# A hybrid trunk layer on eight cores: second norm inside the output projection, last norm inside a two-pass down projection, no barriers in between

### What does this kernel compute?

```python
D_MODEL, D_FF = 2048, 5632
def rmsnorm(x, g):
    y = x * lax.rsqrt(jnp.mean(x * x, axis=-1, keepdims=True) + EPS)
    return y * g

def conv_ffn(xm, p):                 # h: depthwise conv, width 3, over tokens
    h = xm @ p['w_up']
    ...
    a, b = jnp.split(h, 2, axis=-1)
    return (jax.nn.silu(a) * b) @ p['w_down']

def layer_forward(x, mod, p, ...):
    sh1, sc1, g1, sh2, sc2, g2 = mod
    xm = rmsnorm(x, p['norm_mix_g']) * (1.0 + sc1) + sh1
    ...                              # in-projection, SSM, attention
    merged = jax.nn.sigmoid(g_s) * (y_ssm @ p['w_ssm_o']) + jax.nn.sigmoid(g_a) * (o @ p['w_attn_o'])
    x = x + g1 * (merged @ p['w_out'])
    xm2 = rmsnorm(x, p['norm_ffn_g']) * (1.0 + sc2) + sh2
    x = x + g2 * conv_ffn(xm2, p)
    return x
y = rmsnorm(x, final_norm_g)
```

### What was edited?

The output projection adds into rows of x that stay in SBUF (`xrow`), squares each finished tile and sums it with a ones-matmul between its own matmuls, in banks 5 to 7. The norm's scale and shift follow at once, row by row, and the first two up blocks are multiplied with k outermost, as rows of xm2 appear. x1 is stored to HBM beside that. The down projection goes over its weights twice, once for each half of the tokens (640, as two tiles of 320), adds into x1 rows loaded back from HBM (`xr3`), sums squares between its matmuls, norms in place and stores y. The loads of x move to before and during the merge. All barriers from the merge on are gone, and `Norm`, phase G and phase J with them.

```diff
+        xrow = [Region(a, 1280).take(1280) for a in XROW]
         def pe_F(e):
 ...
-            e.wait_ge(s_fdve, NGL)
+                            if b == 0 and mi == 0 and src is z2src:
+                                e.wait_ge(s_fdve, NGL - 2 + ti)
 ...
+            def sums(i):
+                m, ti = mrg_t[i]
+                n = TB[ti][1]
+                e.wait_ge(s_fsq, i + 1)
+                e.matmul(bank(5 + ti)[:, :n], lhsT=ones_b, rhs=sq2s[i % 4][:, :n], start=(m == 0), stop=(m == 15)).then_inc(s_fps, 1)
+            for i, (m, ti) in enumerate(mrg_t):
 ...
+                if m == 0:
+                    e.wait_ge(s_fpool, NMG - 2 + ti)
+                if i >= 5:
+                    e.wait_ge(s_fdve, FO + 2 * (i - 4))
+                for k in range(16):
+                    ins = e.matmul(bank(i % 5)[:, :n], lhsT=wv[:, k, :], rhs=msrc[:, k, t0:t0 + n], start=(k == 0), stop=(k == 15))
+                ins.then_inc(s_fmm, 1)
+                if i >= 2:
+                    sums(i - 2)
         def act_F(e):
 ...
+                e.activation(out=sq2s[i % 4][:, :n], in_=xrow[m][:, t0:t0 + n], func=ACT.Square).then_inc(s_fsq, 1)
 ...
+                e.activation(out=r, in_=bank(5 + ti)[:, :n], func=ACT.Ln, scale=1.0 / D, bias=EPS).then_inc(s_frt, 1)
+                e.wait_ge(s_frt, 2 * ti + 1)
+                e.activation(out=r, in_=r, func=ACT.Exp, scale=-0.5).then_inc(s_frt, 1)
+            for k in range(16):
+                for ci, cols in enumerate((colsA, colsB)):
+                    e.wait_ge(s_fsc, 2 * k + ci + 1)
+                    e.activation(out=cols(xm2v[:, k, :]), in_=cols(tmp2[k % 2]), func=ACT.Identity, bias=sh2[:, k, ci:ci + 1]).then_inc(s_xm2, 1)
         def dve_F(e):
 ...
+                    e.scalar_tensor_tensor(out=cols(x), in0=cols(bank(i % 5)[:, :n]), scalar=g1[:, m, ci:ci + 1], in1=cols(x),
+                                           op0=ALU.mult, op1=ALU.add).then_inc(s_fdve, 1)
+            e.wait_ge(s_frt, 6)
+            for k in range(16):
+                if k >= 2:
+                    e.wait_ge(s_xm2, 2 * (k - 1))
+                for ci, cols in enumerate((colsA, colsB)):
+                    e.scalar_tensor_tensor(out=cols(tmp2[k % 2]), in0=cols(xrow[k]), scalar=a2v[:, k, ci:ci + 1], in1=cols(rstd2),
+                                           op0=ALU.mult, op1=ALU.mult).then_inc(s_fsc, 1)
         def sp_F(e):
 ...
+                p = j - NGL - nF
+                if p >= 0 and p % 8 == 0 and p // 8 < 11:
+                    xload(p // 8)
 ...
+            for m in range(11, 16):
+                xload(m)
+            for m in range(16):
+                e.wait_ge(s_fdve, FO + 6 * (m + 1))
+                e.dma_start(out=x1_T[m * 128:(m + 1) * 128, :], in_=xrow[m]).then_inc(s_x1s, 16)
         def pe_H(e):
+            w0 = [wuse(e, 16) for _ in range(2)]
+            for k in range(16):
+                e.wait_ge(s_xm2, 2 * (k + 1))
+                for h in range(2):
+                    for c0, c1 in ((0, 512), (512, 1024), (1024, NTOK)):
+                        ins = e.matmul(psbig[:, 2048 * h + c0:2048 * h + c1], lhsT=w0[h][:, k, :], rhs=xm2v[:, k, c0:c1], start=(k == 0), stop=(k == 15))
 ...
+        KD = [(0, 16), (16, 16), (32, 12)]
+        for i in range(32):
+            for b, (k0, nk) in enumerate(KD):
+                src = din["wdown"][i % 16][:, k0 * 128:(k0 + nk) * 128]
 ...
         def sp_I(e):
 ...
+                e.dma_start(out=xr3[:, grp(g), :], in_=x1w[:, grp(g), p * HP:(p + 1) * HP]).then_inc(s_ixl[g], 16)
+            def ystore(p, g):
+                e.wait_ge(s_isc, 16 * p + 4 * (g + 1))
+                e.dma_start(out=dout["yT"][:, grp(g), p * HP:(p + 1) * HP], in_=xr3[:, grp(g), :]).then_inc(s_iyl[g], 16)
 ...
         def pe_I(e):
+            for i in range(32):
+                p = i // 16
+                bs = [bank(bankI[(2 * i + t) % 6])[:, 0:320] for t in range(2)]
+                if i >= 3:
+                    e.wait_ge(s_idve, 4 * (i - 2))
+                elif i == 0:
+                    e.wait_ge(s_hdve, 13 * 43)
+                for b, (k0, nk) in enumerate(KD):
+                    wv = wuse(e, 16)
+                    late = i == 0 and b == 2
+                    for t in range(2):
+                        c0 = (2 * p + t) * 320
+                        for k in range(k0, k0 + nk - (1 if late else 0)):
+                            ins = e.matmul(bs[t], lhsT=wv[:, k - k0, :], rhs=act_res3[:, k, c0:c0 + 320], start=(k == 0), stop=(k == 43))
 ...
+                    if b == 0 and i:
+                        sums(i - 1)
+            sums(31)
         def dve_I(e):
 ...
+                        e.scalar_tensor_tensor(out=cols(x), in0=cols(ps), scalar=g2[:, m, ci:ci + 1], in1=cols(x),
+                                               op0=ALU.mult, op1=ALU.add).then_inc(s_idve, 1)
+                if m < 15:
+                    continue
+                e.wait_ge(s_irt, 4 * (p + 1))
+                for k in range(16):
+                    e.scalar_tensor_tensor(out=xr3[:, k, :], in0=xr3[:, k, :], scalar=gv[:, 2, k:k + 1], in1=rstd3,
+                                           op0=ALU.mult, op1=ALU.mult).then_inc(s_isc, 1)
```

More of the change, by code:

```diff
@@ L1382, in build @@
         s_fax = [sem("s_fax%d" % i) for i in range(nF)]
-        s_fst = [sem("s_fst%d" % i) for i in range(nF)]
+        XROW = [Q1 + 5120 + 1280 * i for i in range(5)] + [X0 + 5760] + [X0 + 13312, X0 + 14592] + [EX - 512 + 1280 * i for i in range(3)]
+        XROW += [Q1 + 1280 * i for i in range(4)] + [X0 + 8192]
+        xrow = [Region(a, 1280).take(1280) for a in XROW]
+        rn = Region(X0, 5760)
+        sq2s = [rn.take(480, BF16) for _ in range(4)]
+        rstd2 = rn.take(NTOK)
+        tmp2 = [rn.take(NTOK) for _ in range(2)]
+        s_fxr = [sem("s_fxr%d" % g) for g in range(4)]
+        s_x1s = sem("s_x1s")
+        s_fsq = sem("s_fsq")
+        s_fps = sem("s_fps")
+        s_frt = sem("s_frt")
+        s_fsc = sem("s_fsc")
+        s_xm2 = sem("s_xm2")
         glu_t = [(m, ti) for m in range(8) for ti in range(3)]
@@ L1388, in build, with dve_make_a2 @@
         FO = NGL + 2 * NMG
+        rh = Region(Q1, ARENA - Q1)
+        xm2_at = XM0
+        xm2v = Region(XM0, 10240).take(16 * NTOK, BF16).rearrange("p (k t) -> p k t", k=16)
+        act_res = rh.take(44 * NTOK, BF16)
+        act_res3 = act_res.rearrange("p (k t) -> p k t", k=44)
+        conv_at = rh.at
+        accs = [rh.take(NTOK), rh.take(NTOK)]
+        tls = [rh.take(160) for _ in range(2)]
+        trs = [rh.take(160) for _ in range(2)]
+        rk = Region(ARENA - 672, 672)
+        convw_f = rk.take(264)
+        convw = convw_f.rearrange("p (w c) -> p w c", w=3)
+        convb = rk.take(88)
+        bmL = rk.take(160)
+        bmR = rk.take(160)
+        s_hc = sem("s_hc")
+        def dve_make_a2(e):
+            e.wait_ge(s_modv, 96)
+            e.scalar_tensor_tensor(out=a2v, in0=modv3[:, 64:80, :], scalar=1.0, in1=gv[:, 1, :].unsqueeze(2).broadcast_to([128, 16, 2]),
+                                   op0=ALU.add, op1=ALU.mult).then_inc(s_a1, 1)
         def plan(src, n, done, value):
@@ L1453, in pe_F @@
                             T += 1
[L1454 to L1463, removed]
+            def sums(i):
[4 more added lines that the diff above has]
+            for i, (m, ti) in enumerate(mrg_t):
+                t0, n = TB[ti]
+                if ti == 0:
+                    wv = wuse(e, 16)
[8 more added lines that the diff above has]
+                    sums(i - 2)
+            sums(NMG - 2)
+            sums(NMG - 1)
         def act_F(e):
@@ L1478, in act_F @@
                 e.activation(out=a, in_=a, func=ACT.Sigmoid).then_inc(s_fsig, 1)
-            barrier(e, "act")
+            for i, (m, ti) in enumerate(mrg_t):
+                t0, n = TB[ti]
+                e.wait_ge(s_fdve, FO + 2 * (i + 1))
+                if i >= 4:
+                    e.wait_ge(s_fps, i - 3)
+                e.activation(out=sq2s[i % 4][:, :n], in_=xrow[m][:, t0:t0 + n], func=ACT.Square).then_inc(s_fsq, 1)
+            for ti, (t0, n) in enumerate(TB):
+                r = rstd2[:, t0:t0 + n]
+                e.wait_ge(s_fps, NMG - 2 + ti)
+                e.activation(out=r, in_=bank(5 + ti)[:, :n], func=ACT.Ln, scale=1.0 / D, bias=EPS).then_inc(s_frt, 1)
[5 more added lines that the diff above has]
+                    e.activation(out=cols(xm2v[:, k, :]), in_=cols(tmp2[k % 2]), func=ACT.Identity, bias=sh2[:, k, ci:ci + 1]).then_inc(s_xm2, 1)
         def dve_F(e):
@@ L1499, in dve_F @@
             for i, (m, ti) in enumerate(mrg_t):
[L1500 to L1507, removed]
[L1508 to L1511 removed]
+                t0, n = TB[ti]
+                e.wait_ge(s_fmm, FO + i + 1)
+                e.wait_ge(s_fxr[m // 4], 64)
+                x = xrow[m][:, t0:t0 + n]
+                for ci, cols in enumerate((colsA, colsB)):
```

(180 more changed lines are left out.)

77 lines of the change are left out of this document (11 added, 66 removed).

### Where does the old version spend its time?

How to read it: one execution, slowest core, us unless ns; L and a number is a source line. 1 busy time by engine, 2 the same in 40 slices (tenths; PEclk the granted TensorE clock), 3 DMA queues, 4 the chain that set the end, 5 groups by cost and what they waited for, 6 DMA issues and landing times.

```text
span 2762.3 us, 39783 instructions; the slowest of 8 cores (2741.7 to 2762.3 us)
## 1 busy us (share of the span) xinstructions
PE 2256.1 (82%) x14512; PEld 1276.8 (46%) x14512; DVE 1238.4 (45%) x1970; ACT 757.0 (27%) x1157; POOL 480.4 (17%) x519
## 2 busy tenths in 40 slices
PE   1589887788667678999914999999999979999961
PEld 1345445555444444555502555555555535555530
DVE  1349678886446553432222555555555540111012
ACT  3321246554223233330065222222222210000015
POOL 1111368885000000440000000000000000000000
PEclk9579989999888898999956999999999989999985
DMA  9999766767666665889543333333333314555536
GB/s 250 150 191 177 154 122 129 145 128 181 150 149 132 137 136 142 199 211 228 158 151 66 62 61 61 61 61 61 62 61 61 62 44 110 120 118 117 114 101 228
DMA packets 188606, 348.81 MB, mean 126 GB/s; under 512 B 44160, under 2 KB 139136, under 8 KB 188032
## 3 DMA queue, kind: packets, MB, share of 16 engines
q0 software_dynamic: 50304, 180.38, 37.1%
q1 hardware_dynamic: 138112, 165.90, 20.1%
HBM read 447.52 MB, written 73.79 MB: 189 GB/s over the span
## 4 chain that ended last, share of the span: by engine, by line
PE 66%; DMA 11%; DVE 10%; ACT 6%; issue 5%; SPq 1%; POOL 1%; POOLq 0%; DVEq 0%; ACTq 0%
PE psbig L1690 28%; PE psbig L1778 14%; PE psbig L724 8%; PE psbig L1460 5%; PE psbig L1450 5%; DMA arena<-wmod 3%; DMA arena<-q_D 3%; PE psbig L1437 1%; DVE arena L518 1%; DVE arena L519 1%; DVE arena L517 1%; ACT arena L1599 1%; DMA arena<-x_T 1%; ACT arena L1585 1%; DMA arena<-ssmc 1%
## 5 line engine op out<-in xcount | busy, mean ns | idle before, releaser
L1690 PE MATMUL psbig<-arena 128*128 128x512 bf16 (+1 forms) x4224 | 764.0, 344 | 22.4 <-DMA arena<-wupa 22.4
L1690 PEld LDWEIGHTS psbig<-arena 128*128 128x128 bf16 x4224 | 413.8, 98 | 372.8 <-issue 25.9
L1778 PE MATMUL psbig<-arena 128*128 128x480 bf16 (+1 forms) x2112 | 382.9, 345 | 21.7 <-DMA arena<-wdown 21.7
L724 PE MATMUL psbig<-arena 128*128 128x480 bf16 (+1 forms) x1536 | 329.4, 373 | 10.3 <-DMA arena<-wgs 6.7
L1778 PEld LDWEIGHTS psbig<-arena 128*128 128x128 bf16 x2112 | 207.1, 98 | 197.5 <-issue 24.5
L1702 ACT ACTIVATE arena<-psbig,arena 128x1280 f32<-128x1280 f32 x88 | 125.0, 1420 | 596.5 <-PE psbig L1690 596.5
L724 PEld LDWEIGHTS psbig<-arena 128*128 128x128 bf16 x1536 | 158.7, 105 | 150.1 <-issue 54.9
L1794 DVE SCALAR_TENSOR_TENSOR arena<-psbig,arena 128x384 f32<-128x384 f32 (+1 forms) x96 | 37.8, 435 | 360.4 <-PE psbig L1778 360.4
L1585 ACT ACTIVATE arena<-arena 128x5120 bf16<-128x5120 f32 x8 | 35.7, 4460 | 573.3 <-DMA arena<-x_T 573.3
L1722 DVE SCALAR_TENSOR_TENSOR arena<-psbig,arena 128x159 f32<-128x159 f32 x88 | 33.7, 383 | 352.3 <-ACT arena L1702 352.3
L475 PE MATMUL psbig<-arena 128*128 128x480 bf16 (+1 forms) x864 | 158.3, 344 | 0.0
(11 more groups left out here) (210 smaller groups left out, 2774.7 us busy)
## 6 DMA issues: line engine op xcount, KB each, us to landing
arena<-wmod POOLq DMA_DIRECT2D x96, 512.0 KB, 11.8
arena<-wupa POOLq DMA_DIRECT2D x44, 512.0 KB, 5.4
arena<-wupb POOLq DMA_DIRECT2D x44, 512.0 KB, 5.4
arena<-x_T SPq DMA_DIRECT2D x8, 2560.0 KB, 9.9
arena<-wdown POOLq DMA_DIRECT2D x32, 512.0 KB, 8.3
sg_T<-arena SPq DMA_DIRECT2D x64, 240.0 KB, 5.7
arena<-sg_T SPq DMA_DIRECT2D x64, 240.0 KB, 4.5
x_T<-arena SPq DMA_DIRECT2D x64, 240.0 KB, 2.1
```

What stands on the lines that cost most here:

```text
L724: ins = e.matmul(bank(b)[:, :n], lhsT=wv[:, k, :], rhs=xm3[:, k, t0:t0 + n], start=(k == 0), stop=(k == 15))
L1690: ins = e.matmul(psbig[:, base + c0:base + c1], lhsT=wv[:, k, :], rhs=xm2v[:, k, c0:c1], start=(k == 0), stop=(k == 15))
L1778: ins = e.matmul(bank(T % 8)[:, :n], lhsT=w3[k // 16][:, k % 16, :], rhs=act_res3[:, k, t0:t0 + n], start=(k == 0), stop=(k == 43))
```

### How long did it take before?

| | |
|---|---|
| median of 3 runs | 2771.18 us (2767.39 to 2772.21) |
| the profiled execution, timed | 2763.79 us |
| its span on the slowest core | 2762.3 us |
| TensorE busy / VectorE / ScalarE / GpSimd | 2256.1 / 1238.4 / 757.0 / 480.4 us |
| chain that ended last | PE 66%, DMA 11%, VectorE 10%, ScalarE 6% |
| HBM | 447.52 MB read, 73.79 MB written, 189 GB/s |

### What was expected?

From the output projection on, the path was taken as TensorE's matmuls plus three gaps; -82 -20 +18 -72 +8 = -148 us, from 2771 to 2623 us, range 2598 to 2650.

### Did it help?

The kernel now needs 5.4% less time.

The changed kernel takes 2618.68 us (median; 2613.02 to 2654.62) against 2769.28 for the kernel before (four executions of each), a ratio of 0.9461 (95% interval 0.943 to 0.9493): 5.4% faster, where 2623 us was forecast. In a few executions the cores of one die had a lower granted clock; ratios leave those out, and of one experiment (the extra buffer) only a single execution remains, so it is judged by its trace.

A forecast was written before the change was run, and what follows sets the result against it.

The forecast's parts named there:

- Second norm: Between output and up projection: the 118 us gap becomes about 36, with row scaling taking some 30; 82 us saved.
- Up to down: Between up and down projection: weights are prefetched and only the last k waits, so 20 of 21.8 us go.
- Tail: Behind the last down matmul: root 5 us, sixteen rows 14, store and end about 8; 27 instead of 99, 72 saved.
- Down projection: Its 2816 matmuls take 392 us instead of 383 and 64 ones-matmuls add 9: 18 us lost.
- the norm of the first half hides: Between the two down passes: three tile pairs of 12 us run before a bank is missed, so the norm hides.
- The term for the matmuls themselves: In the down projection: 2816 matmuls of 320 columns at 0.139 us each are 392 us instead of 383.
- the three gaps: TensorE's idle phase boundaries at second norm, up to down and the end: 82, 20 and 72 us saved.
- Merge: At the merge: 7.2 MB of x loads push the DMA share from 0.82 past 1; 8 us of stall.
- The way to a slower kernel: Down projection: doubled weights starve TensorE; over 6.2 us per block, 96 blocks add 160 us, about 2785; chance of slower 0.02.

The follow-up runs named there:

- the extra buffer: Changed kernel with an own buffer for the second down pass's first four x1 rows, loaded at the down projection's start: 2610.14 us in the one execution left.

### Why was the prediction right, and where a step was not?

**The main cause: the work between the phases went under matmuls.** From the output projection to the second pair of up blocks a core takes 187.4 us instead of 273.3, the idle time between up and down is gone (21.4 us), and behind the last down matmul come 22.2 us instead of 98.2. These three make -183 us; TensorE's own busy time fell by only 15. The forecast had 82, 20 and 72 us for them, 174 together; they measured 85.9, 21.4 and 76.0.

**Second norm, 82 forecast, 85.9 measured.** In the old norm a block of 320 tokens took 24 to 25 us, as ScalarE squared it, waited for the sums and scaled it. Three parts were undone alone. With a barrier that keeps the first up pair from starting as rows appear, the stage from the output projection to the second up pair is 18.3 us longer. With the ones-matmuls behind the projection, and so the squares too, it is 10.6 longer. With x1 stored and read back ahead of the scaling it is 15.7 longer (12.9 on the cores whose neighbour was not reloading at the time, 18.6 on the others). So keeping x on chip is a real part and not the main one. If the three add up they make 44.6 of 85.9 us; the other 41 were not tried one by one. What is left to explain them is that four serial blocks gave way to one pass with the scaling split between VectorE and ScalarE, and that the old barriers and the unprefetched first weights went. The scaling was taken as 1.7 us a row; it ran at 1.59.

**Up to down, 20 forecast, 21.4 measured.** A barrier put back there, with no down weights ahead of it, costs 20.0 us: some 8 for the last up tile on ScalarE and VectorE and 10.5 for the first weight load, read on one core, and 2.6 in the down projection behind them.

**Tail, 72 forecast, 76.0 measured.** 27 us were expected behind the last matmul, 22 came: 3 to the root, 12.8 for sixteen rows of 640 elements where 14 were taken, and 6 to the end of the last store. In the kernel before, 33.6 of 99 us in the chain of waits were four named transfers (1.78, 9.63, 9.05 and 13.12 us) that now lie under matmuls or don't exist. The parts of the tail were read from the two traces; none was undone in a run, so how the 76 us split between transfers and overlapped arithmetic is not shown.

**Down projection, 18 lost forecast, 30.0 lost: here a step failed.** The forecast said that the norm of the first half hides, since three tile pairs of 12 us can run before a bank is missed. It does not: TensorE stands for 19.5 us in the mean (16.3 to 22.2). After the root, VectorE scales four y rows (3.3 us), SyncE stores them (12.0 us) and reads the next four x1 rows into their place (13.9 us); only then can VectorE take row 16, the first of the second pass. The forecast counted banks and left out both that chain of transfers and the order of TensorE's queue, in which the sum of row 16 stands ahead of most matmuls of row 17 and all of row 18.

With the sums of rows 16 to 18 moved behind those matmuls the wait only shrank to 14.2 us and the down projection by 5.8, because the weight loads then ran on beside the reload (2.50 MB in 25 us, where 0.32 MB had come in 15), which took 22.8 us. With a buffer of its own for the four rows, the wait was 5.6 us on every core and the time from the output projection to the end 14.3 us less. So about 14 us are the store and reload, and 5.6 the scaling. Both edits together were not tried.

The term for the matmuls themselves was too large in turn: 88 matmuls of 320 columns with two sums take 12.23 us, 0.136 us each. The 0.139 of the forecast was the busy time of one form over its count, 98.2 us over 704, and that counts the end of every 44th matmul, which overlaps the next tile. So about 10 us were lost there and not 18. That the total came so close is in part luck: the three gaps gave 9 us more than forecast and the merge cost 3 less, while the down projection lost 12 more and 2 came ahead of the GLU.

The Trainium skill, "DMA: Bandwidth & Descriptors", section "Issuing engines are not separate DMA queues", says that transfers started by any engine run on the same 16 DMA engines and interleave. The traces agree: SyncE's reload went from 13.9 to 22.8 us when GpSimd's weight loads ran beside it, at a DMA share of 1.01 and 1.03.

**Merge, 8 lost forecast, 4.7 lost.** The step said that the DMA share passes 1 with the x loads in it, and that TensorE stalls. Over 136 us of the merge the share was 0.80 to 0.88 over the cores before and 0.89 to 0.95 after, so it did not pass 1. On the slowest core of each trace the stage did not lengthen at all (180.9 and 180.7 us), but those are two different cores: over all eight, GLU and merge went from 179.7 us (178.9 to 180.9) to 184.4 (180.0 to 188.5), and to means of 182.2 to 187.5 in the six variants that share it. The stall is there: TensorE waits for a merge weight for 1.7 to 6.8 us on every core, 4.0 in the mean, and never did before. So the mechanism was right, the share and the size too high.

**The way to a slower kernel** was that the down weights, read twice, starve TensorE. They did not: at 144 GB/s and a DMA share of 0.80 the first pass ran its rows in 12.23 us each with no wait for weights in the timeline. Its price of 160 us also counted all 96 weight blocks as full ones, though every third holds only 12 of 16 tiles.

### What carries over to other kernels?

Where phases are bound by matmuls and joined by norms, look at what each engine does in series in the gap, and move squares and sums under the matmuls before and the scaling under those behind; keeping x on chip was worth only 15.7 of the 85.9 us here. When a pass's buffer is reused for the next pass, count store, reload and the queue position of what waits for them, not only the banks that are free: a small extra buffer bought here what reordering could not. Compare stages on every core, since the slowest core of one trace and of the next are different ones and can hide or invent some 10 us.

### What did the runs show of the hardware?

A reload of x1 alone, in packets of 4.5 KB in the mean (6.91 MB in 1520), ran at 407 GB/s on one core with a DMA share of 1.02. In the merge of the changed kernel, with packets of 2.0 KB in the mean (32.33 MB in 16000), 248 GB/s already took a share of 0.93. A share of the DMA engines is thus no measure of bytes left, and the estimate of 240 GB/s for the reload, taken from the merge, was too low for rows of 5 KB. The size of the packets is not the whole of it: with the same packets of 4.5 KB and a share of 1.00, cores 2 and 3 moved only 310 and 317 GB/s while both reloaded.

The Trainium skill, "HBM Reference", section "Specifications (TRN2)", says that the two cores of a domain share its bandwidth, about 358 GB/s each when both stream, and that a core streaming alone measures well above that share. The trace with the reload agrees with the second half: while core 1 moved these 407 GB/s, core 0 moved 63, each core's time counted from its own first instruction. It agrees with the first half in that neighbours slow each other, and not in the figure: cores 2 and 3, and 4 and 5, reloaded at once, and each moved 310 to 317 GB/s at a DMA share of 0.99 to 1.00, less than 358. On these four cores the stage with the reload took 205.9 us, and 200.4 on the four whose neighbour was not reloading.

In the 22 us wait between the down passes TensorE's clock fell to 1.2 GHz (granted 0.50 in the last 15 us); it was at 1.2 GHz too in the first 4 us of the up projection behind the 7.4 us wait of the second norm. The 88 matmuls behind the wait between the passes took 13.2 us where the others take 12.1, so the wait costs about 1 us more than its length.
